# Eight value tiles in flight, queries loaded ahead of values, three early scores: a hybrid decoder layer on eight cores

## The chip, the cores and the metric

One Trainium2 chip, all 8 cores, one program on each and no exchange between them. The metric is the device time in microseconds of the slowest core; the time of a kernel is the median of its runs.

## The reference

One decoder layer over a sequence of 2048 tokens with 1024 features, all in float32.

```python
h = rmsnorm(x, norm_attn_g)
proj = h @ w_in                 # dq, dk, dv (512 each), sq, sk, sv (512 each)
# A: differential attention, 4 heads x 2 maps, partial rotary on dq and dk, causal
a = softmax(q1 k1) - lam * softmax(q2 k2);  d_out = rmsnorm(a @ dv) * (1 - lambda_init)
# B: stick-breaking attention, 8 heads, strictly causal
A[t, s] = sigmoid(z_ts) * prod_{s < j < t} (1 - sigmoid(z_tj));  s_out = rmsnorm(A @ sv)
x = x + concat(d_out, s_out) @ w_out
x = x + (silu(h2 @ w_gate) * (h2 @ w_up)) @ w_down      # h2 = rmsnorm(x, norm_ffn_g)
return rmsnorm(x, final_norm_g)
```

## The kernel before, in words

Each core projects keys and values for all 2048 tokens and queries for its own 256 (every eighth token), does attention for its own tokens and then the feed-forward part for them. Every product is done in three passes of float32r parts (high x high, high x low, low x high). The order of work on each engine is written out by hand; semaphores join the engines, and SP issues nearly all transfers from one queue, in order.

**Projection.** 40 units (`UNITS`) give queries and keys; unit `o` goes into PSUM bank `o % 6`, where banks 0 to 3 are the halves of the two `wide` tensors and 4 and 5 are `out_bank`. VectorE reads each bank in `scale(o)` (line 588, semaphore `scaled`). High and low parts go to scratch tensors in DRAM.

**Values.** `V_TILES` is 32: two groups of weights (stick, then differential) times 16 tiles of 128 tokens. `v_products(m, c)` (line 742) adds chunk `c` of 8 of the inner dimension to tile `m`: three products of 128x128 by 128x512. Tiles use four banks, `turn` 0 and 1 and `out_bank` 0 and 1, in turn. Tiles 0 to 3 are worked chunk by chunk, because the weights' parts (`v_hi` by ScalarE, line 474; `v_lo` by VectorE, line 614) are still being made as the last units pass; tiles 4 to 31 follow one after another, each when the copy of tile `m - 4` is done (`copy_v`, ScalarE, line 483, which waits for the store that last used its buffer). SP stores each tile (`store_v`, line 300), and behind some tiles calls `load_first`: after tile 20 the keys of head pairs 0 and 1, after tile 24 the third keys and two value loads, after tile 27 the first query and the third value load, after tile 28 the other queries. The rooms in SBUF of these loads are those of the normalised input of tokens that are done with.

**Seam and stick stage.** Attention goes in 48 steps, 24 for the sticks. In step `i`: `score` on TensorE (line 983) into `wide[i % 2]`, when `scan` `i - 2` has read it; `gate` on ScalarE (sigmoid, line 989); `scan` on VectorE (line 1149), a running product into `product[unit % 3]`, one unit being one or two steps; `differ` on GpSimd (line 1251) into `attn`; `turn` on TensorE three steps later (8 transposes, line 1015) into the `turn` banks; an evacuation on ScalarE (line 1079); `apply` on TensorE four steps later (16 products with the values, line 1030). `EARLY_STEPS` scores are put between the last value tiles, each with its gate. The rooms `product` and `attn` lie over the normalised input, so the first scan waits for all value products (`v_projected`). At time 5 VectorE also uses `g_mix`, which SP loads once all values are stored.

**Behind it** come the differential steps, the output product and the feed-forward stage, whose weight rooms reuse those of keys, values and queries.

Of the kernel before, what the change touches and what calls it, by code (L numbers as in the profile page):

```python
# [8 lines left out]
F32R = mybir.dt.float32r  # L9
# [3 lines left out]
ACT = mybir.ActivationFunctionType  # L13
# [3 lines left out]
P = 128  # L17
SEQ = 2048
D_MODEL = 1024
# [74 lines left out]

V_LOADS_AT = {UNITS - 2: (0, 1, 2, 3), UNITS: (4, 5), UNITS + 1: (6, 7)}
V_SPLITS_AT = {UNITS - 1: (0, 1), UNITS + 1: (2, 3), UNITS + 3: (4, 5)}
EARLY_STEPS = 2
MAGIC = 1.5 * 2 ** 23
PACKED = P + OWN // TOK_TILES

# [21 lines left out]
def project_programs(nc, ctx, C, D, base):  # L122
# [64 lines left out]

    bank = [C["wide"][i // 2][:, i % 2 * BLK:(i % 2 + 1) * BLK] for i in range(4)] + [held[:] for held in C["out_bank"]]
    sum_bank, col_bank = C["turn"]
    v_bank = C["turn"] + C["out_bank"]  # L190

    x_loaded = [sem(f"x_loaded{s}") for s in range(SUBS)]
    x_hi, x_lo, squared, added = sem("x_hi"), sem("x_lo"), sem("squared"), sem("added")
# [212 lines left out]
    def scalar(act, first_gate):  # L406
# [69 lines left out]
        def copy_v(m):  # L476
            act.wait_ge(v_projected, m + 1)
            if m < 4:
                act.wait_ge(scaled, UNITS)
            else:  # L480
                act.wait_ge(v_stored[m % 4], 16 * (m // 4))
            t = m % TOK_TILES
            act.activation(v_out[m % 4][:], v_bank[m % 4][:], ACT.Copy, scale=C["rstd_col"][:, TILES + t:TILES + t + 1]).then_inc(v_copied, 1)

        act.dma_start(C["g_attn"][:], D["g_attn"]).then_inc(g_loaded, 16)
        act.preload_act_table_set("trig_and_small")
# [204 lines left out]
    def tensor(pe, first_score):  # L691
        def unit(o):
            n, b = unit_at(o)
            hi, lo = (own_hi, own_lo) if b is None else (h_hi[b], h_lo[b])
            s, w = w_slot(LOAD_OF[o]), width_of(o)
            if o >= BANKS:

                pe.wait_ge(scaled, o - BANKS + 1)
            seg = OWN_SEG if b is None else b
            opens = o == min(u for u in range(UNITS) if unit_at(u)[1] == b)  # L700
            for c in range(KC):
                if c % 4 == 0:
                    pe.wait_ge(w_lo_made, 2 * LOAD_OF[o] + 1 + c // 4)
                if opens:
                    pe.wait_ge(x_lo, seg * KC + c + 1)
                for i, (w_part, h_part) in enumerate(((w_hi, hi), (w_lo, hi), (w_hi, lo))):
                    mm = pe.matmul(bank[o % BANKS][:, 0:w], w_part[s][:, c, :], h_part[:, c, :], start=(c == 0 and i == 0),  # L707
                                   stop=(c == KC - 1 and i == 2))
            mm.then_inc(projected, 1)

        def cols(g):

            if g == 0:
                pe.wait_ge(C["ones_set"], 1)
            else:
                pe.wait_ge(var_made, g)
            pe.wait_ge(added, (g + 1) * (KC - 1))
            for t in range(seg_width(g) // P):
                at_col = col_of(g).start + t
                mm = pe.matmul(col_bank[:, at_col:at_col + 1], seg_sum(g)[:, t * P:(t + 1) * P], C["ones"][:, 0:1], start=True, stop=True)  # L720
            mm.then_inc(summed, 1)

        def rows(g):

            tiles = seg_width(g) // P
            pe.wait_ge(diag_made, g + 1)
            if g:
                pe.wait_ge(row_made, g)
            pe.matmul(sum_bank[:, 0:seg_width(g)], C["ones"][:], diag_of(g)[:, 0:tiles, :], start=True, stop=True).then_inc(spread, 1)

        def v_products(m, c):
            group, t = divmod(m, TOK_TILES)
            b, cols = t // 4, slice(t % 4 * P, (t % 4 + 1) * P)
            if t == 0:
                pe.wait_ge(v_lo_made, group * KC + c + 1)
            if c == 0:

                pe.wait_ge(*(row_made, SEGS) if m < 4 else (v_copied, m - 3))
                if m in (2, 3):
                    pe.wait_ge(scaled, UNITS - 4)  # L740
            for i, (h_part, w_part) in enumerate(((h_hi, v_hi), (h_lo, v_hi), (h_hi, v_lo))):
                mm = pe.matmul(v_bank[m % 4][:], h_part[b][:, c, cols], w_part[c][:], start=(c == 0 and i == 0),  # L742
                               stop=(c == KC - 1 and i == 2))
            if group == 0 and t == TOK_TILES - 1 and c < KC - 1:
                mm.then_inc(v_used, 1)
            if c == KC - 1:
                mm.then_inc(v_projected, 1)

        for o in range(UNITS):
            unit(o)  # L750
            if o in COLS_AFTER:
                cols(COLS_AFTER[o])
            if o in ROWS_AFTER:
                rows(ROWS_AFTER[o])

        for c in range(KC):
            for m in range(4):
                v_products(m, c)
        for m in range(4, V_TILES):
            if V_TILES - m <= EARLY_STEPS:  # L760
                first_score(pe, m - (V_TILES - EARLY_STEPS))
            for c in range(KC):
                v_products(m, c)
# [97 lines left out]
def attention_programs(nc, ctx, C, D, M, base):  # L861
# [7 lines left out]
    at = lambda n, s, where, d=F32: nc.alloc_sbuf_tensor_at("a_" + n, s, d, offset=where)  # L869
    K = 1024  # L870
    k_st = [at(f"k{s}", [P, 2, SEQ], base + 16 * K * s, F32R) for s in range(K_RING)]
    v_sb = [at(f"v{s}", [P, TOK_TILES, COLS], base + 48 * K + 8 * K * s) for s in range(V_RING)]
    q_st = [at(f"q{s}", [P, 2, 2, OWN], base + 72 * K + 4 * K * s, F32R) for s in range(Q_RING)]
    union = base + 88 * K
    probs = [at(f"probs{s}", [P, 4, CHUNK], home) for s, home in enumerate([union + 16 * K * s for s in range(SETS)] + [base + 172 * K])]

    product = [at(f"product{s}", [P, SEQ + 8], union + 4 * (SEQ + 8) * s) for s in range(3)]
    attn_room = union + 12 * (SEQ + 8)
    attn = [at(f"attn{s}", [P, CHUNK], attn_room + 4 * CHUNK * s) for s in range(ATTN_RING)]
    assert attn_room + 4 * CHUNK * ATTN_RING <= base + 136 * K  # L880
# [24 lines left out]
    def load_k(sp, g):  # L905
        if g >= K_RING:
            sp.wait_ge(S["scored"], steps_through(g - K_RING))
        for i in range(2):
            for m in range(2):
                first = g * COLS + m * HEAD_DIM  # L910
                sp.dma_start(k_st[g % K_RING][i * HEAD_DIM:(i + 1) * HEAD_DIM, m, :].rearrange("r (b t) -> r b t", b=BLOCKS).bitcast(F32),
                             C["k_scr"][first:first + HEAD_DIM, :, i, :]).then_inc(k_loaded[g % K_RING], 16)
# [17 lines left out]
    def load_first(sp, m):  # L930

        if m == TOK_TILES + 4:
            for done, count in C["qk_stored"]:
                sp.wait_ge(done, count)
            load_k(sp, 0)
            load_k(sp, 1)
        if m == TOK_TILES + 8:
            for done in C["v_stored"]:
                sp.wait_ge(done, 16 * TOK_TILES // 4)
            load_k(sp, 2)  # L940
            load_v(sp, 0)
            load_v(sp, 1)
        if m == TOK_TILES + 11:
            load_q(sp, 0)
            load_v(sp, 2)
        if m == TOK_TILES + 12:
            for g in range(1, Q_RING):
                load_q(sp, g)

    def sync(sp):  # L950
        sp.dma_start(lambdas[:], D["lambdas"].partition_broadcast(P)).then_inc(S["lam_loaded"], 16)
# [169 lines left out]
    def vector(dve):  # L1121
# [7 lines left out]
        def room_of(s):  # L1129
            return s["c"] * CHUNK if s["t"] else CHUNK  # L1130

        def scan(s):

            i, held, at_col = s["i"], product[s["unit"] % 3], room_of(s)
            dve.wait_ge(S["gated"], i + 1)
            if i == 0:

                chain(dve.memset(zero, 0.0))
                dve.wait_ge(C["v_projected"], V_TILES)
                dve.wait_ge(C["masks_made"], 2)  # L1140
                for buf in product:
                    chain(dve.memset(buf[:, SEQ:SEQ + 1], 1.0))
            if s["opens"] and s["unit"] >= 3:
                dve.wait_ge(S["differed"], last_step_of_unit(s["unit"] - 3) + 1)
            begin, least = 1.0, C["strict"][:]
            if not s["opens"]:
                dve.wait_ge(S["scanned"], i)
                begin, least = held[:, CHUNK:CHUNK + 1], zero.to_broadcast([P, CHUNK])
            dve.tensor_tensor_scan(held[:, at_col:at_col + CHUNK][:, ::-1], z[i % 2][:][:, ::-1], least[:, ::-1], begin,  # L1149
                                   ALU.mult, ALU.max).then_inc(S["scanned"], 1)  # L1150
# [86 lines left out]
    def gpsimd(pool):  # L1237
# [6 lines left out]

        def differ(s):

            i, held, at_col = s["i"], product[s["unit"] % 3], s["c"] * CHUNK if s["t"] else CHUNK
            pool.wait_ge(S["scanned"], i + 1)
            if i >= ATTN_RING:
                pool.wait_ge(S["turned"], 2 * (i - ATTN_RING) + 2)  # L1250
            pool.tensor_tensor(attn[i % ATTN_RING][:], held[:, at_col + 1:at_col + CHUNK + 1], held[:, at_col:at_col + CHUNK], ALU.subtract)\  # L1251
                .then_inc(S["differed"], 1)
# [37 lines left out]
def ffn_programs(nc, ctx, C, D, M, base, out):  # L1290
# [1 line left out]
    sem = lambda n: ctx.enter_context(nc.semaphore("f_" + n))  # L1292
    at = lambda n, s, where, d=F32: nc.alloc_sbuf_tensor_at("f_" + n, s, d, offset=base + 1024 * where)

    w_raw = [at(f"wraw{s}", [P, D_MODEL], w) for s, w in enumerate((32, 36, 40, 44, 64, 68))]
    w_homes = (0, 8, 16, 24, 72, 80)
    w_hi = [at(f"whi{s}", [P, D_MODEL], w, F32R) for s, w in enumerate(w_homes)]
    w_lo = [at(f"wlo{s}", [P, D_MODEL], w + 4, F32R) for s, w in enumerate(w_homes)]
    x_own, y = at("xown", [P, KC, OWN], 48), at("y", [P, TILES, D_MODEL], 48)
# [437 lines left out]
```

## Time and profile before

| | |
|---|---|
| time, median of 3 runs | 802.31 us (802.03 to 804.35) |
| time of the profiled execution | 804.5 us |
| its span, slowest core (3) | 802.7 us |
| spans of the other cores | 793.7 to 801.8 us |
| TensorE busy | 757.3 us, 94% |
| VectorE, ScalarE, GpSimd busy | 432.7, 325.8, 143.5 us |
| moved by DMA | 125.77 MB, 157 GB/s |

The profile is that of core 3 unless a core is named; its times run from its first instruction. A product's row lasts longer than the distance to the next, since products overlap, so a loss on TensorE is best read from start to start. DVE is VectorE, ACT ScalarE, POOL GpSimd, PE TensorE, SPq the transfers that SP issues. The value stage runs from about 235 to 417 us, the stick stage from there to about 510.

### The profile page before, as it was taken

Reading aid. Unit: us, or ns where it says so; the run is one execution under the profiler, and the core shown is the slowest. Engines: PE = TensorE matmul, PEld = TensorE weight load, DVE = VectorE, ACT = ScalarE, POOL = GpSimd, SP = SyncE. Lnnn points to the kernel's source line nnn. Section 1 sums busy time; section 2 is a strip of 40 time slices with the busy share of each in tenths; the row PEclk is TensorE's granted clock in tenths of the full one; section 3 lists DMA queues with packets and bytes.
Section 4 is the critical chain, followed back from the end, with each engine's and each line's share of the span. In section 5 each row is a group of like instructions: output and inputs, shape, how many; then the busy total and the mean of one; then the engine's idle time right before and its main releaser. Section 6 shows DMA issues by size and latency. Waiting matters only on the chain.

```text
span 802.7 us, 11339 instructions; the slowest of 8 cores (793.7 to 802.7 us)
## 1 busy us (share of the span) xinstructions
PE 757.3 (94%) x4384; PEld 662.1 (82%) x4384; DVE 432.7 (54%) x587; ACT 325.8 (41%) x569; POOL 143.5 (18%) x130
## 2 busy tenths in 40 slices
PE   4999989999998999999979999998999999999997
PEld 2878768888886888888858998777889999999996
DVE  4686776446765000200018877788555665655654
ACT  5654463111123111311125666677654534434433
POOL 1244520133311000000006565201012000000000
PEclk9999988999999999999998999999999999999999
DMA  6637357343364711139964587675362565565521
GB/s 190 184 121 224 121 204 244 113 110 145 118 204 128 248 42 51 53 89 226 251 200 112 138 201 170 136 186 214 106 210 72 192 191 202 161 197 194 167 97 52
DMA packets 63749, 125.77 MB, mean 157 GB/s; under 512 B 6704, under 2 KB 26928, under 8 KB 63568
## 3 DMA queue, kind: packets, MB, share of 16 engines
q1 hardware_dynamic: 61552, 123.49, 51.7%
q10 hardware_dynamic: 2048, 1.41, 0.6%
q8 instruction: 35, 0.57, 0.3%
q0 software_dynamic: 96, 0.14, 0.1%
q14 instruction: 18, 0.15, 0.1%
HBM read 95.24 MB, written 28.61 MB: 154 GB/s over the span
## 4 chain that ended last, share of the span: by engine, by line
PE 54%; DVE 11%; issue 5%; DMA 5%; POOL 4%; ACT 3%; SPq 3%; DVEq 0%; ACTq 0%; POOLq 0%
PE turn L742 10%; PE out L742 9%; PE out L1625 8%; PE turn L1625 8%; PE wide L1400 7%; PE out L1030 5%; PE wide L983 4%; DMA p_swapped<-p_raw 2%; PE turn L1015 2%; SPq L277 2%; POOL p_swapped L381 1%; DVE p_out L609 1%; DVE p_raw L604 1%; PE wide L1409 1%; DMA p_wraw<-in_w_qk 1%
## 5 line engine op out<-in xcount | busy, mean ns | idle before, releaser
L707 PE MATMUL wide<-p_hhi,p_whi 128*128 128x512 f32 x184 | 74.9, 407 | 13.5 <-DVE p_wlo L552 8.7
L1434 DVE TENSOR_TENSOR f_wlo<-f_wraw,f_whi 128x1024 fp32r<-128x1024 f32 x66 | 77.3, 1220 | 11.0 <-ACT f_whi L1430 11.0
L1251 POOL TENSOR_TENSOR a_attn<-a_product 128x1024 f32<-128x1024 f32 x24 | 45.4, 1893 | 200.9 <-DVE a_product L1149 200.9
L1030 PEld LDWEIGHTS out<-a_v,a_attnt 128*128 128x128 f32 x576 | 71.1, 195 | 6.5 <-issue 3.4
L707 PE MATMUL wide<-p_hhi,p_wlo 128*128 128x512 f32 x184 | 72.9, 396 | 0.0
L707 PE MATMUL wide<-p_hlo,p_whi 128*128 128x512 f32 x184 | 72.9, 396 | 0.0
L1030 PE MATMUL out<-a_v,a_attnt 128*128 128x64 f32 (+1 forms) x576 | 70.3, 276 | 2.3 <-ACT a_attnt L1079 1.2
L983 PE MATMUL wide<-a_k,a_q 128*128 128x512 f32 x192 | 59.0, 435 | 11.8 <-ACT a_probs L1071 5.8
L457 ACT ACTIVATE p_out<-p_raw 128x512 fp32r<-128x512 f32 (+1 forms) x40 | 23.2, 586 | 113.0 <-DVE p_raw L604 89.2
L1430 ACT ACTIVATE f_whi<-f_wraw 128x1024 fp32r<-128x1024 f32 x66 | 65.1, 1043 | 0.0
L707 PEld LDWEIGHTS wide<-p_hhi,p_whi 128*128 128x128 f32 x184 | 35.3, 192 | 23.4 <-DVE p_wlo L552 8.7
L742 PE MATMUL turn<-p_vhi,p_hhi 128*128 128x512 f32 x128 | 50.0, 391 | 3.4 <-DVE p_vlo L614 3.4
L1079 ACT ACTIVATE a_attnt<-turn 128x512 f32<-128x512 f32 x72 | 39.2, 597 | 32.9 <-PE turn L1015 32.9
L983 PEld LDWEIGHTS wide<-a_k,a_q 128*128 128x128 f32 x192 | 34.7, 200 | 21.2 <-issue 16.4
L1625 PE MATMUL turn<-f_h2hi,f_whi 128*128 128x256 f32 x176 | 50.0, 284 | 0.3 <-DVE f_h2lo L1515 0.3
L1625 PE MATMUL out<-f_h2hi,f_whi 128*128 128x256 f32 x176 | 49.9, 283 | 0.0
L742 PE MATMUL out<-p_vhi,p_hhi 128*128 128x512 f32 x128 | 49.8, 389 | 0.0
L742 PE MATMUL turn<-p_vhi,p_hlo 128*128 128x512 f32 x128 | 49.8, 389 | 0.0
L742 PE MATMUL turn<-p_vlo,p_hhi 128*128 128x512 f32 x128 | 49.8, 389 | 0.0
L1625 PE MATMUL out<-f_h2lo,f_whi 128*128 128x256 f32 x176 | 49.8, 283 | 0.0
L1625 PE MATMUL out<-f_h2hi,f_wlo 128*128 128x256 f32 x176 | 49.8, 283 | 0.0
L742 PE MATMUL out<-p_vhi,p_hlo 128*128 128x512 f32 x128 | 49.8, 389 | 0.0
(188 smaller groups left out, 1826.7 us busy)
## 6 DMA issues: line engine op xcount, KB each, us to landing
k_scratch<-p_out SPq DMA_DIRECT2D x32, 512.0 KB, 3.8
a_k<-k_scratch SPq DMA_DIRECT2D x32, 512.0 KB, 9.9
f_wraw<-in_w_gate SPq DMA_DIRECT2D x22, 512.0 KB, 3.5
f_wraw<-in_w_up SPq DMA_DIRECT2D x22, 512.0 KB, 5.0
f_wraw<-in_w_down SPq DMA_DIRECT2D x22, 512.0 KB, 5.0
p_xraw<-in_x_all SPq DMA_DIRECT2D x16, 512.0 KB, 5.3
v_scratch<-p_vout SPq DMA_DIRECT2D x32, 256.0 KB, 2.0
a_v<-v_scratch SPq DMA_DIRECT2D x8, 1024.0 KB, 6.7
```

Source lines behind the costliest of these rows:

```text
L277: sp.dma_start(swap_room(o)[to:to + ROT, 0:width_of(o)], raw[o % 2][source:source + ROT, 0:width_of(o)])\
L457: act.activation(out_hi[o % 2][:, 0:w], raw[o % 2][:, 0:w], ACT.Copy).then_inc(out_hi_made, 1)
L707: mm = pe.matmul(bank[o % BANKS][:, 0:w], w_part[s][:, c, :], h_part[:, c, :], start=(c == 0 and i == 0), stop=(c == KC - 1 and i == 2))
L742: mm = pe.matmul(v_bank[m % 4][:], h_part[b][:, c, cols], w_part[c][:], start=(c == 0 and i == 0), stop=(c == KC - 1 and i == 2))
L983: mm = pe.matmul(out, query, keys, start=part == 0, stop=part == 1)
L1030: mm = pe.matmul(o_bank[n % 2][:, cols], attn_t[2 * (u["u"] % 2) + half][:, j * P:(j + 1) * P], v_sb[g % V_RING][:, u["c"] * CHUNK_TILES + ...
L1079: act.activation(attn_t[2 * (u["u"] % 2) + half][:], turn_bank[half][:], ACT.Copy).then_inc(S["evacuated"], 1)
L1251: pool.tensor_tensor(attn[i % ATTN_RING][:], held[:, at_col + 1:at_col + CHUNK + 1], held[:, at_col:at_col + CHUNK], ALU.subtract)\
L1400: mm = pe.matmul(z[t][:, cols], left, right[:, cols], start=False, stop=last and i == 2)
L1430: eng.activation(w_hi[q % RING][:], w_raw[q % RING][:], ACT.Copy).then_inc(S["w_hi"], 1)
L1434: dve.tensor_tensor(w_lo[q % RING][:], w_raw[q % RING][:], w_hi[q % RING][:].bitcast(F32), ALU.subtract).then_inc(S["w_lo"], 1)
L1625: mm = pe.matmul(into, w[slot][:, chunk], h[:, c, :], start=(c == 0 and i == 0), stop=(c == KC - 1 and i == 2))
```

## The change

1. Value tiles 0 to 7 are open at the same time. Tiles 4 to 7 take the four halves of the `wide` tensors, each once `scale` has read the projection result that lay there. Order: chunks 0 to 3 for tiles 0 to 3, chunks 0 to 3 for tiles 4 to 7, chunks 4 and 5 for all eight, chunks 6 and 7 tile by tile. From tile 8 on, four banks are used as before.
2. Behind tile 24 SP issues the first query, the third keys and the other queries; behind tile 27 the three value loads. Queries now lie at 48 to 64 KB and values at 64 to 88 KB of the work area, where it was values 48 to 72 and queries 72 to 88; two weight buffers of the feed-forward stage move with them.
3. The first unit's product has a room of its own at 184 KB, clear of the normalised input. The first two scans no longer wait for the value products; that wait moves to scan 2 on VectorE and to the first `differ` on GpSimd. `EARLY_STEPS` goes from 2 to 3.

```diff
-EARLY_STEPS = 2
+EARLY_STEPS = 3
...
-    v_bank = C["turn"] + C["out_bank"]
+    v_banks = C["turn"] + C["out_bank"] + bank[0:4]
+    v_bank_of = lambda m: v_banks[m if m < 8 else m % 4]
...
         def v_products(m, c):
-            if t == 0:
+            if t == 0 or m == 4:
                 pe.wait_ge(v_lo_made, group * KC + c + 1)
             if c == 0:
-                pe.wait_ge(*(row_made, SEGS) if m < 4 else (v_copied, m - 3))
-                if m in (2, 3):
-                    pe.wait_ge(scaled, UNITS - 4)
+                if m < 2:
+                    pe.wait_ge(row_made, SEGS)
+                elif m < 8:
+                    pe.wait_ge(scaled, UNITS - 4 if m < 4 else UNITS - 7 + m)
+                else:
+                    pe.wait_ge(v_copied, m - 3 if m >= 12 else m - 7)
...
-        for c in range(KC):
+        for c in range(4):
             for m in range(4):
                 v_products(m, c)
-        for m in range(4, V_TILES):
+        for m in range(4, 8):
+            for c in range(4):
+                v_products(m, c)
+        for c in (4, 5):
+            for m in range(8):
+                v_products(m, c)
+        for m in range(8):
+            for c in (6, 7):
+                v_products(m, c)
+        for m in range(8, V_TILES):
...
-    v_sb = [at(f"v{s}", [P, TOK_TILES, COLS], base + 48 * K + 8 * K * s) for s in range(V_RING)]
-    q_st = [at(f"q{s}", [P, 2, 2, OWN], base + 72 * K + 4 * K * s, F32R) for s in range(Q_RING)]
+    v_sb = [at(f"v{s}", [P, TOK_TILES, COLS], base + 64 * K + 8 * K * s) for s in range(V_RING)]
+    q_st = [at(f"q{s}", [P, 2, 2, OWN], base + 48 * K + 4 * K * s, F32R) for s in range(Q_RING)]
...
+    first_product = at("firstproduct", [P, SEQ + 8], base + 184 * K)
+    product_of = lambda unit: product[(unit - 1) % 3] if unit else first_product
...
         if m == TOK_TILES + 8:
+            load_q(sp, 0)
             load_k(sp, 2)
-            load_v(sp, 0)
-            load_v(sp, 1)
-        if m == TOK_TILES + 11:
-            load_q(sp, 0)
-            load_v(sp, 2)
-        if m == TOK_TILES + 12:
             for g in range(1, Q_RING):
                 load_q(sp, g)
+        if m == TOK_TILES + 11:
+            for g in range(V_RING):
+                load_v(sp, g)
...
         def scan(s):
-            i, held, at_col = s["i"], product[s["unit"] % 3], room_of(s)
+            i, held, at_col = s["i"], product_of(s["unit"]), room_of(s)
             dve.wait_ge(S["gated"], i + 1)
             if i == 0:
                 chain(dve.memset(zero, 0.0))
+                dve.wait_ge(C["masks_made"], 2)
+                chain(dve.memset(held[:, SEQ:SEQ + 1], 1.0))
+            if s["unit"] == 1 and s["opens"]:
                 dve.wait_ge(C["v_projected"], V_TILES)
-                dve.wait_ge(C["masks_made"], 2)
                 for buf in product:
                     chain(dve.memset(buf[:, SEQ:SEQ + 1], 1.0))
-            if s["opens"] and s["unit"] >= 3:
+            if s["opens"] and s["unit"] >= 4:
...
         def differ(s):
+            if i == 0:
+                pool.wait_ge(C["v_projected"], V_TILES)
             pool.wait_ge(S["scanned"], i + 1)
...
-    w_raw = [at(f"wraw{s}", [P, D_MODEL], w) for s, w in enumerate((32, 36, 40, 44, 64, 68))]
-    w_homes = (0, 8, 16, 24, 72, 80)
+    w_raw = [at(f"wraw{s}", [P, D_MODEL], w) for s, w in enumerate((32, 36, 40, 44, 80, 84))]
+    w_homes = (0, 8, 16, 24, 64, 72)
```

## Rows read from the trace of the kernel before

**Rows 1.** spans of the cores (core: span, mean granted TensorE clock)
```profile
core 0: 801.8 us, clock 0.985
...
core 3: 802.7 us, clock 0.984
```

**Rows 2.** waits of TensorE, 225 to 265 us (total, times, longest)
```profile
PE turn L742 <- DVE p_vlo L614: 3.4, 2, 3.1
```

**Rows 3.** chain that ended last, 255 to 300 us (start, us, what)
```profile
272.14 10.88 PE out L742 x48
```

**Rows 4.** time line of TensorE, opening of the values (start, us, instruction, [idle before])
```profile
235.37 0.39 PE L742 MATMUL turn<-p_vhi,p_hhi 128*128 128x512 f32 x1
...
249.52 0.50 PE L742 MATMUL turn<-p_vhi,p_hhi 128*128 128x512 f32 x1 [3.12 <-DVE p_vlo L614]
...
261.10 0.39 PE L742 MATMUL turn<-p_vhi,p_hhi 128*128 128x512 f32 x1
```

**Rows 5.** time line of VectorE at the opening
```profile
248.78 1.29 DVE L614 TENSOR_TENSOR p_vlo<-p_vraw,p_vhi 128x512 fp32r<-128x512 f32 x2
249.99 0.69 DVE L588 TENSOR_TENSOR p_raw<-wide,p_rstdrow 128x512 f32<-128x512 f32 x1
```

**Rows 6.** time line of TensorE at the seam
```profile
404.51 1.16 PE L983 MATMUL wide<-a_k,a_q 128*128 128x512 f32 x4 [1.81 <-issue]
...
417.08 0.39 PE L742 MATMUL out<-p_vlo,p_hhi 128*128 128x512 f32 x1
420.37 1.17 PE L983 MATMUL wide<-a_k,a_q 128*128 128x512 f32 x4 [2.91 <-DVE a_product L1149]
422.83 2.05 PE L983 MATMUL wide<-a_k,a_q 128*128 128x512 f32 x4 [1.28 <-DVE a_product L1149]
...
430.90 1.19 PE L983 MATMUL wide<-a_k,a_q 128*128 128x512 f32 x4
431.92 1.89 PE L1030 MATMUL out<-a_v,a_attnt 128*128 128x64 f32 x16
433.65 1.04 PE L1015 MATMUL turn<-ident_sb,a_attn 128*128 128x128 f32 x8
434.45 1.18 PE L983 MATMUL wide<-a_k,a_q 128*128 128x512 f32 x4
```

**Rows 7.** time line of SP's queue of transfers at the seam
```profile
381.02 11.59 SPq L928 DMA_DIRECT2D a_v<-v_scratch  x1
...
396.62 2.77 SPq L920 DMA_DIRECT2D a_q<-q_scratch  x4
...
420.30 0.33 SPq L954 DMA_DIRECT2D g_mix<-in_g_mix  x1
```

**Rows 8.** transfers issued 398.8 to 399.4 us (KB each, us to landing)
```profile
a_q<-q_scratch SPq DMA_DIRECT2D x1, 128.0 KB, 5.6
```

**Rows 9.** time line of VectorE at the seam
```profile
417.94 2.29 DVE L1149 TENSOR_TENSOR_SCAN a_product<-wide,strict 128x1024 f32<-128x1024 f32 x1
```

**Rows 10.** TensorE by stretch (length, busy, granted clock, DMA share, GB/s)
```profile
404.00:406.00 2.00, 1.49 (x7) 1.00 1.13 326
...
426.00:427.00 1.00, 1.00 (x5) 0.50 0.00 0
```

**Rows 11.** transfers issued at 381.0 us
```profile
a_v<-v_scratch SPq DMA_DIRECT2D x1, 1024.0 KB, 18.7
```

**Rows 12.** time line of GpSimd at the seam
```profile
420.31 1.89 POOL L1251 TENSOR_TENSOR a_attn<-a_product 128x1024 f32<-128x1024 f32 x1 [168.71 <-DVE a_product L1149]
```

**Rows 13.** core 0, line 742 (count, min/median/max ns, first to last start)
```profile
L742 PE MATMUL turn<-p_vhi,p_hhi x48: 389/389/723, 234.3 to 292.4; 128*128 128x512 f32 x48
```

**Rows 14.** core 0, time line of TensorE at the seam
```profile
428.26 1.18 PE L983 MATMUL wide<-a_k,a_q 128*128 128x512 f32 x4
```

**Rows 15.** time line of TensorE, differential stage
```profile
561.11 1.46 PE L983 MATMUL wide<-a_k,a_q 128*128 128x512 f32 x4 [1.92 <-ACT a_probs L1071]
```

**Rows 16.** the mixing gain's load at the seam
```profile
DMA to landing us min/median/max: 3.5/3.5/3.5
```

More of the change, by code:

```diff
@@ L482, in copy_v @@
             t = m % TOK_TILES
-            act.activation(v_out[m % 4][:], v_bank[m % 4][:], ACT.Copy, scale=C["rstd_col"][:, TILES + t:TILES + t + 1]).then_inc(v_copied, 1)
+            act.activation(v_out[m % 4][:], v_bank_of(m)[:], ACT.Copy, scale=C["rstd_col"][:, TILES + t:TILES + t + 1]).then_inc(v_copied, 1)
         act.dma_start(C["g_attn"][:], D["g_attn"]).then_inc(g_loaded, 16)
@@ L733, in v_products @@
             b, cols = t // 4, slice(t % 4 * P, (t % 4 + 1) * P)
-            if t == 0:
+            if t == 0 or m == 4:
                 pe.wait_ge(v_lo_made, group * KC + c + 1)
             if c == 0:
-                pe.wait_ge(*(row_made, SEGS) if m < 4 else (v_copied, m - 3))
-                if m in (2, 3):
-                    pe.wait_ge(scaled, UNITS - 4)
+                if m < 2:
[4 more added lines that the diff above has]
+                    pe.wait_ge(v_copied, m - 3 if m >= 12 else m - 7)
             for i, (h_part, w_part) in enumerate(((h_hi, v_hi), (h_lo, v_hi), (h_hi, v_lo))):
-                mm = pe.matmul(v_bank[m % 4][:], h_part[b][:, c, cols], w_part[c][:], start=(c == 0 and i == 0),
+                mm = pe.matmul(v_bank_of(m)[:], h_part[b][:, c, cols], w_part[c][:], start=(c == 0 and i == 0),
                                stop=(c == KC - 1 and i == 2))
@@ L1245, in differ @@
         def differ(s):
-            i, held, at_col = s["i"], product[s["unit"] % 3], s["c"] * CHUNK if s["t"] else CHUNK
+            i, held, at_col = s["i"], product_of(s["unit"]), s["c"] * CHUNK if s["t"] else CHUNK
+            if i == 0:
+                pool.wait_ge(C["v_projected"], V_TILES)
             pool.wait_ge(S["scanned"], i + 1)
```

## The prediction

> **What bounds the kernel now.** I read first the spans of all cores: core 3 ends last at 802.7 us, core 0 next at 801.8 us [rows 1]. The cores exchange nothing, so the time is that of the core that ends last, and a gain on one core alone moves the end only to the next. Then I read the page's slices, where TensorE is full nearly everywhere; so what can be won is its holes, and the change touches three places with holes: the opening of the value products, the first score, and the seam between values and attention.
>
> The opening: between 225 and 265 us TensorE waits 3.4 us in two pieces for low halves of the value weights [rows 2]. The better measure is from start to start. 48 value products take 10.88 us, 0.2267 each or 5.44 per tile [rows 3]. Four tiles of 24 products should take 21.76 us; from the first product at 235.37 to the first of the fifth tile at 261.10 it is 25.73 [rows 4], so 3.97 us are lost. The order is chunk by chunk over four tiles, one chunk lasts 2.72 us, and the halves of chunks 4 to 7 are made later than that pace asks for: those of 4 and 5 at 248.78 [rows 5], when the products want chunk 4 at 235.37 + 4 x 2.72 = 246.25.
>
> The first score, between tiles 29 and 30 (counted from 0), starts after a wait of 1.81 us that is labelled "issue" [rows 6]. What the profile shows arriving then is the first query load: its issues run from 396.62 to 399.39 [rows 7], and one issued at the end of that stretch takes 5.6 us to land [rows 8], so about 404.4, against the score at 404.51. Start to start the loss is about 2.0 us, since the products before it stopped at 402.54 (the 26th tile after 261.10).
>
> The seam: the last value product starts at 417.08, so the next could start at T = 417.31. The third score starts at 420.37 (3.06 lost), the fourth at 422.83 (2.46 later, of which 1.02 is the third's own work and 1.44 lost) [rows 6]. The cause stands on VectorE: the first scan waits for the end of all value products, because it writes over their room, and starts at 417.94 [rows 9]. From 422.83 to the sixth score at 430.90 the same work that in the steady stage is 1.02 (score) + 0.80 (turn) + 1.02 + 1.73 (apply) + 0.80 = 5.37 takes 8.07: 2.70 us are the granted clock, 0.50 in 426 to 427, the lower level of 1.2 GHz [rows 6, 10]. From the sixth score on TensorE goes step by step without a hole.
>
> **The change, part by part.**
>
> *Eight tiles open.* Removed: the 3.97 us. Chunks 0 to 3 now run for tiles 0 to 7 (21.76 us) before chunk 4 is wanted, at 235.37 + 21.76 = 257.1, while its half is ready by about 249.5 [rows 5]; chunk 6 is wanted 10.9 us later still, and the wait for it showed only 0.3 us at the old place. New: tiles 4 to 7 use the wide banks, so each waits until one of the last four projection results has been read. The last of them is read from 249.99, done by 250.7 [rows 5]; tile 7 wants its bank at 235.37 + 10.88 + 3 x 2.72 = 254.4. So it costs nothing, with 3.7 us of cover; without it, each us late is a us. Tiles 8 to 11 wait for copies 0 to 3, and tile 0 is complete 9.5 us before tile 8 begins, since the last chunk pairs last 1.36 us per tile. The number of products is the same.
>
> *Queries before values.* Moved on SP's queue: the four issues of the first query go from behind tile 27 to behind tile 24, ahead of the third key load; twelve more query issues follow, the three value loads go behind tile 27. Sixteen query issues and four of keys at about 0.69 us (four in 2.77 [rows 7]) are 14 us, from about 372 to 386, and end before tile 27 is copied at 388. The stores of tiles 25 and 26 stand behind them on SP; the copies that need their buffers back are those of 29 and 30, over 10 us later. Removed: the 2.0 us before the first score. It is now at 235.37 + 29 x 5.44 = 393.1, about 18 us after the query is issued; landings range from 5.6 [rows 8] to 18.7 us, the longest [rows 11], so the loss that stays is between 0 and 0.7; I take 0, as nothing but keys is ahead of it. The values are first needed at 416.5 (below), 28 us after their issue, against the 18.7. One value load held SP for 11.59 us while two megabytes were ahead of it [rows 7]; as long a hold from 389 ends near 402, before the last store is asked for at 413.
>
> *Three early scores, first product in its own room.* Scans 0 and 1 run while tiles 29 to 31 do, and cost TensorE nothing. A score between tiles takes about 0.96 us (1.00 from 404.51). So the value stage ends at T' = 235.37 + 32 x 5.44 + 2.9 = 412.35. Counted from T': score 3 at 0, its buffer free; GpSimd's first difference waits for the end of the products, starts about 0.3 and takes 1.89 [rows 12], so the turn starts at 2.3, a new hole of 1.3; VectorE's scan 2 starts at 0.63, as 417.94 did after T, and ends at 2.92; score 4 from 3.1; apply at 4.1 (value load needed here), turn at 5.9, score 5 at 6.7. Scan 3 follows scan 2 and ends near 5.3, in time for score 5. So the sixth score starts at 419.0 in place of 430.90.
>
> *Sum on core 3:* 3.97 + 2.0 + 3.06 + 1.44 + 2.70 - 1.3 = 11.9 us, which is 430.90 - 419.0. Core 0 by the same two readings: first value product at 234.3, sixth score at 428.26 [rows 13, 14]; new sixth score 234.3 + 174.1 + 2.9 + 6.7 = 418.0, a gain of 10.3, end at 791.5. Core 3 would end at 790.8; the other six, worked out in the same way, end earlier than core 0. So the end moves from 802.7 to 791.5, by 11.2. The profiled execution took 804.5, which makes 793.3; the median of the runs is 2.2 lower, 802.31, which makes **791.1 us**.
>
> *Clock at the new hole.* It fell after 2.91 idle, 1.02 work and 1.44 idle; after 1.92 idle elsewhere four score products took 1.46 in place of 1.2 [rows 15], so it fell there too; after the 1.81 before the first score it stayed at 1.00 [rows 10]. A hole of 1.3 is below all of these: I take no fall, and 2.7 us as the upper bound.
>
> *GpSimd beside VectorE.* Difference and scan now start together at T'. Before, the first difference (420.31) lay beside the scan from 420.33 and took its usual 1.89 us [rows 12], so I charge nothing. The Trainium skill, SBUF — State Buffer, section "Who interferes with whom", says that the two engines share a port pair as an exclusive lock for the whole instruction, though not for a VectorE operation with at most one SBUF input; a scan that reads its gate from PSUM is of that kind. If the lock held all the same, the turn would start 2.6 us later, and the sum would be 9.3 by that in place of 11.9.
>
> *The rest.* The feed-forward rooms that move change no wait: each is in the ring place of the same last user. The mixing gain is loaded after the last store: issued 2.99 after T [rows 7] and landing 3.5 later [rows 16], so T' + 6.5; VectorE wants it after scan 4, near T' + 7.7, and TensorE has about a us more to spare.
>
> **The rivals.**
> *The clock falls at the new hole.* For: two holes of 2 to 3 us did it. Against: 1.81 did not. It gives back up to 2.7: 793.8.
> *A seam wait of one to three us stays or appears* (the lock above, the gain load, a query still late): 792 to 794. Against: each has cover in the rows.
> *The time is given back behind the seam*, no change: that would need the stick stage to be paced by scan and difference. A scan takes 2.3 and a difference 1.9 of a step of 3.55 us, and TensorE has no hole between 430.90 and 434.45 [rows 6, 12]; this gives 802 and is unlikely.
> *Slower:* the value loads, now last of 7 megabytes, come so late that the first apply waits. To lose, they must land later than T' + 4.1 + 11.2 = 427.7, that is 39 us after their issue, twice the 18.7 [rows 11]; at 45 us it would be 808.
>
> **How the numbers follow.** Forecast (gain 10 to 12.5): 0.70. Clock: 0.12. Seam waits: 0.10. Given back: 0.05. Slower: 0.03. From the first three, faster is 0.92; same (within 0.3%, 2.4 us, about what a measurement of this kernel can tell from no change) is 0.05, slower 0.03. The range is 789.0 (core 0 also at core 3's gain, and a us) to 795.0 (clock and a us of waits).
>
> **What would show it.** Right: no wait for the value weights' halves after 235 us; value products without a hole from there but for three scores; first score near 393 with no wait; score 3 directly behind the last product; one hole of about 1.3 us ahead of the first turn; granted clock 1.00 through 412 to 425; score 5 about 6.7 after the last product. Wrong: a wait on the banks of tiles 4 to 7, on a value load at the first apply, on the gain load, or a clock of 0.50 at the seam; or a new hole of TensorE later in the stick stage.

## The result: faster by 1.3%, and the profile after

The changed kernel takes 0.9873 of the time before (95% interval 0.9834 to 0.9912), 10.2 us less, where 11.2 was forecast. Its profiled execution took 792.19 us against 804.5 (forecast 793.3), and that is also the median of the three executions that are compared (forecast 791.1). Executions in which one die's clock was lowered are left out of all comparisons. Two later timings of the same kernel on other chips gave 0.9841 (0.981 to 0.9873) and 0.9872 (0.9842 to 0.9901).

Spans of the cores (span, mean granted clock), which answer to [rows 1]:

```profile
core 0: 789.0 us, clock 0.988
...
core 4: 789.6 us, clock 0.992
...
core 7: 790.4 us, clock 0.992
```

Core 7 ends last, with cores 0, 3 and 4 within 2 us of it; no single core carries the end. TensorE's only wait from 225 to 440 us on core 7, which answers to [rows 2]:

```profile
PE turn L1028 <- POOL a_attn L1268: 1.1, 1, 1.1
```

The waits for the weights' halves and for the first query are gone; one hole is left. TensorE's time line there (start, us, instruction, idle before), for [rows 4] and [rows 6]:

```profile
234.73 0.39 PE L746 MATMUL turn<-p_vhi,p_hhi 128*128 128x512 f32 x1
...
392.49 1.07 PE L996 MATMUL wide<-a_k,a_q 128*128 128x512 f32 x4
...
405.18 1.07 PE L996 MATMUL wide<-a_k,a_q 128*128 128x512 f32 x4
...
411.53 1.07 PE L996 MATMUL wide<-a_k,a_q 128*128 128x512 f32 x4
413.71 1.09 PE L1028 MATMUL turn<-ident_sb,a_attn 128*128 128x128 f32 x8 [1.12 <-POOL a_attn L1268]
414.61 1.16 PE L996 MATMUL wide<-a_k,a_q 128*128 128x512 f32 x4
...
418.14 1.18 PE L996 MATMUL wide<-a_k,a_q 128*128 128x512 f32 x4
```

From the first value product at 234.73 to the first score are 157.76 us, which is 29 tiles of 5.44: no hole. (Scores are numbered from 0.) The third, score 2, follows 12.69 later, two tiles and twice 0.91. Score 3 starts where the last value product leaves off, and distances "behind the last value product" are counted from there: score 4 starts at 3.08, score 5 at 6.61. From the first value product to score 5 all eight cores take 183.4 us; before, the three cores nearest the end took 195.5 (core 3), 193.9 (core 0) and 194.2 (core 7). The clock in that stretch (length, busy, clock, DMA share, GB/s), for [rows 10]:

```profile
412.00:414.00 2.00, 0.88 (x6) 1.00 0.35 134
414.00:416.00 2.00, 2.00 (x17) 1.00 0.50 126
```

VectorE and GpSimd at the seam, for [rows 9] and [rows 12]:

```profile
395.98 2.29 DVE L1164 TENSOR_TENSOR_SCAN a_firstproduct<-wide,strict 128x1024 f32<-128x1024 f32 x1
400.98 2.35 DVE L1164 TENSOR_TENSOR_SCAN a_firstproduct<-wide,a_firstproduct,small 128x1024 f32<-128x1024 f32 x1 [2.71 <-ACT wide L1002]
...
412.17 2.29 DVE L1164 TENSOR_TENSOR_SCAN a_product<-wide,strict 128x1024 f32<-128x1024 f32 x1
...
419.05 0.43 DVE L1230 TENSOR_SCALAR g_mix<-g_mix 128x512 f32<-128x512 f32 x1
```

```profile
411.77 3.74 POOL L1268 TENSOR_TENSOR a_attn<-a_firstproduct 128x1024 f32<-128x1024 f32 x2 [160.99 <-PE out L746]
```

Scans 0 and 1 now lie 16 and 11 us ahead of scan 2, under the value tiles. The first difference starts 0.24 behind the end of the products, beside scan 2; two differences take 3.74, 1.87 each, and the scan 2.29 as elsewhere, so neither slowed the other. SP's queue, for [rows 7]:

```profile
372.14 2.34 SPq L935 DMA_DIRECT2D a_q<-q_scratch  x4
...
377.42 8.19 SPq L935 DMA_DIRECT2D a_q<-q_scratch  x12
...
388.32 11.06 SPq L943 DMA_DIRECT2D a_v<-v_scratch  x3
...
414.54 0.33 SPq L967 DMA_DIRECT2D g_mix<-in_g_mix  x1
```

The first query goes out at 372.14, 20 us ahead of its score; three value loads hold SP for 11.06 us from 388.32; the gain goes out at 414.54.

### The profile page after: what moved, and what is told of

Its sections match the earlier page's. It is cut to its first block, busy times and chain, and to the rows that moved or that the text cites. A ratio compares the mean times of both kernels' runs of the same rounds, so it can differ in the third digit from the quotient of the medians.

```text
span 790.4 us, 11340 instructions; the slowest of 8 cores (783.2 to 790.4 us)
## 1 busy us (share of the span) xinstructions
PE 751.4 (95%) x4384; PEld 658.1 (83%) x4384; DVE 433.3 (55%) x588; ACT 326.0 (41%) x569; POOL 142.6 (18%) x130
## 4 chain that ended last, share of the span: by engine, by line
PE 70%; DVE 5%; ACT 3%; issue 3%; DMA 2%; POOL 1%; ACTq 0%; DVEq 0%; POOLq 0%
PE out L746 10%; PE turn L746 10%; PE wide L708 8%; PE out L1642 8%; PE turn L1642 8%; PE wide L1417 8%; PE out L1043 5%; PE wide L996 4%; PE out L708 3%; PE wide L746 3%; PE turn L1028 2%; PE wide L1426 1%; DVE wide L1174 1%; DMA p_wraw<-in_w_qk 1%; DVE small L1176 1%
## 5 line engine op out<-in xcount | busy, mean ns | idle before, releaser
L996 PE MATMUL wide<-a_k,a_q 128*128 128x512 f32 x192 | 54.9, 411 | 6.0 <-ACT a_probs L1084 6.0
L1642 PE MATMUL turn<-f_h2lo,f_whi 128*128 128x256 f32 x176 | 49.8, 283 | 0.0
L1642 PE MATMUL turn<-f_h2hi,f_wlo 128*128 128x256 f32 x176 | 49.8, 283 | 0.0
L1268 POOL TENSOR_TENSOR a_attn<-a_product 128x1024 f32<-128x1024 f32 x22 | 41.6, 1894 | 28.0 <-DVE a_product L1164 28.0
L996 PEld LDWEIGHTS wide<-a_k,a_q 128*128 128x128 f32 x192 | 32.9, 189 | 14.4 <-issue 9.7
L746 PE MATMUL turn<-p_vhi,p_hhi 128*128 128x512 f32 x112 | 43.6, 389 | 0.0
L746 PE MATMUL turn<-p_vhi,p_hlo 128*128 128x512 f32 x112 | 43.6, 389 | 0.0
L746 PE MATMUL turn<-p_vlo,p_hhi 128*128 128x512 f32 x112 | 43.6, 389 | 0.0
## 6 DMA issues: line engine op xcount, KB each, us to landing
a_k<-k_scratch SPq DMA_DIRECT2D x32, 512.0 KB, 10.1
```

The costliest lines, as they stand in the source:

```text
L746: mm = pe.matmul(v_bank_of(m)[:], h_part[b][:, c, cols], w_part[c][:], start=(c == 0 and i == 0), stop=(c == KC - 1 and i == 2))
L996: mm = pe.matmul(out, query, keys, start=part == 0, stop=part == 1)
L1642: mm = pe.matmul(into, w[slot][:, chunk], h[:, c, :], start=(c == 0 and i == 0), stop=(c == KC - 1 and i == 2))
```

## The experiments

Ratios are to the kernel before on the same chip, with 95% intervals; 0.1% is 0.8 us. Three chips were used, each with its own runs of the kernel before: one for `tiles_only`, `queries_only`, `queries_late` and `after_again`; one for `two_scores`, `long_hole`, `fill_hole` and `after_third`; one for `seam_old`, `tiles_old`, `fill_again` and `values_later`. On the third the changed kernel itself was not run, so the distance to it goes there by its ratios on the other two, 0.9841 and 0.9872. The seam's part alone on the kernel before was not run.

### Each part alone, and the swap undone

*The eight tiles alone* (`tiles_only`), the kernel before with

```diff
+    v_banks = C["turn"] + C["out_bank"] + bank[0:4]
-        for c in range(KC):
+        for c in range(4):
             for m in range(4):
                 v_products(m, c)
```

and the rest of that part. Expected:

> The kernel before with the eight open tiles alone; two early scores, old loads, old seam. If the parts add up, the loss of 4.0 to 4.8 us at the opening goes and the time falls by about as much. My theory: not all of it. The first query's arrival is set by transfers that were full in those slices, so the first score, wanted 4 us earlier, waits longer: of the 4 us, 2 to 4 are given back there and the kernel gains 0.5 to 2.5 us; the wait ahead of the first score grows from 0.3 to 1.8 us to 3 to 6 us. Rival: SP's whole order moves with the copies, the query comes 4 us earlier too, and the gain is 4 us.

Measured: 0.9938 (0.991 to 0.9967), 5.0 us. My theory fell, and the rival held. Core 5, which ended last, TensorE at the first score and SP's queries:

```profile
399.31 1.07 PE L996 MATMUL wide<-a_k,a_q 128*128 128x512 f32 x4
...
415.07 2.04 PE L996 MATMUL wide<-a_k,a_q 128*128 128x512 f32 x4 [2.90 <-DVE a_product L1162]
```

```profile
376.02 12.60 SPq L941 DMA_DIRECT2D a_v<-v_scratch  x2
...
392.63 2.55 SPq L933 DMA_DIRECT2D a_q<-q_scratch  x4
```

No core waits for its query: the first score starts 30 tiles of 5.44 behind the first value product on all eight. The first query goes out at 392.63, where it was 396.62 [rows 7]: the loads on SP start when tile 24 is copied, the whole order moves with it, and the old waits of 0.3 to 1.8 us (on four cores) go too. The seam is as it was.

*The order of loads alone* (`queries_only`):

```diff
         if m == TOK_TILES + 8:
+            load_q(sp, 0)
             load_k(sp, 2)
-            load_v(sp, 0)
-            load_v(sp, 1)
```

> The kernel before with only the order of loads and the rooms of queries and values changed. The wait ahead of the first score goes on every core. By the sum that is 2.0 us on core 3 and 0.5 on cores 0 and 7, so the end moves by 0.5 to 1.5 us only. Rival: the later value loads reach the first apply (needed at about 428) late, and the time stays or rises.

Measured: 0.9972 (0.9945 to 1.0), 2.2 us and barely told from nothing. The wait ahead of the first score is gone on all eight cores and no apply waits for values. The first score of core 3, which ended last:

```profile
403.72 1.07 PE L981 MATMUL wide<-a_k,a_q 128*128 128x512 f32 x4
```

*The change with the old loads* (`queries_late`):

```diff
         if m == TOK_TILES + 8:
-            load_q(sp, 0)
             load_k(sp, 2)
+            load_v(sp, 0)
+            load_v(sp, 1)
+        if m == TOK_TILES + 11:
+            load_q(sp, 0)
```

> The changed kernel with the old order of loads and the old rooms: eight tiles, first product's room and three early scores stay. The first score is then wanted near 393, while the query is issued only behind tile 27 and lands near 400: a wait of 5 to 9 us ahead of the first score, and a clock at 0.50 behind it, so 6 to 10 us slower than the changed kernel, 793 to 801. Rival: the swap is worth only the 0.5 to 2 us that the profile before shows, and this kernel is within 2 us of the changed one.

Measured: 0.9943 (0.9916 to 0.997), beside 0.9841 for the changed kernel on that chip: 8 us slower, in the span expected. TensorE of core 0:

```profile
397.85 2.04 PE L998 MATMUL wide<-a_k,a_q 128*128 128x512 f32 x4 [5.44 <-issue]
...
405.86 1.07 PE L998 MATMUL wide<-a_k,a_q 128*128 128x512 f32 x4
```

```profile
398.00:400.00 2.00, 2.00 (x5) 0.50 1.06 303
...
402.00:404.00 2.00, 2.00 (x10) 1.00 0.84 253
```

The first score waits 5.44 us (3.4 to 5.7 over the cores), and behind it the clock is 0.50 for some 3 us, so that the next score comes 8.01 later in place of 6.35 (8.0 to 9.1 over the cores). `tiles_only` has the old order too, and no such wait: what makes it here is the third early score, which is wanted a tile earlier. The swap is worth some 2 us by itself and 8 beside that score.

*The changed kernel again* (`after_again`), unchanged. Expected:

> The changed kernel once more, on this chip: 11 us below the kernel before (10 to 12.5), no wait for weights' halves, one hole of about 1.1 us at the seam, granted clock 1.00 there. Rival: a part of the first gain was the draw of that run, and it is below 9 us here.

Measured: 0.9841 (0.981 to 0.9873), 12.8 us, just above the span expected and uncertain by 2.5; the same seam on every core.

### The seam: two scores, no room, a shorter and a longer hole

*Two early scores* (`two_scores`):

```diff
-EARLY_STEPS = 3
+EARLY_STEPS = 2
```

> The changed kernel with two early scores in place of three; the first product's own room stays. My theory: the room does nearly all, because scans 0 and 1 are done either way. Behind the last value product score 2 and score 3 run, the hole ahead of the first turn shrinks to about 0.3 us, but scan 2 can start only after gate 2, at 2.3 us, so score 4 waits 1.6 us; the sixth score comes 8.3 us after the last value product in place of 6.6, less the 0.9 that score 2 no longer takes before it: 0.7 us slower than the changed kernel. Rival: the third early score is what the seam's gain hangs on, 3 us or more slower, with a clock at 0.50.

Measured: 0.9899 (0.9873 to 0.9925) beside 0.9872: 2.2 us between the middles, though the intervals overlap. Cores 4 and 3:

```profile
414.21 1.09 PE L1028 MATMUL turn<-ident_sb,a_attn 128*128 128x128 f32 x8 [0.21 <-POOL a_attn L1268]
416.98 1.17 PE L996 MATMUL wide<-a_k,a_q 128*128 128x512 f32 x4 [1.68 <-DVE a_product L1164]
...
420.51 1.18 PE L996 MATMUL wide<-a_k,a_q 128*128 128x512 f32 x4
```

```profile
416.65 1.17 PE L996 MATMUL wide<-a_k,a_q 128*128 128x512 f32 x4 [1.68 <-DVE a_product L1164]
...
422.14 2.06 PE L996 MATMUL wide<-a_k,a_q 128*128 128x512 f32 x4
```

```profile
416.00:418.00 2.00, 1.35 (x8) 1.00 0.59 223
418.00:420.00 2.00, 2.00 (x12) 0.52 0.00 0
```

The holes are about those expected, 0.21 and 1.68 us on all cores. On cores 1, 2, 4 and 6 score 5 comes 8.5 us behind the last value product, as worked out (8.3). On cores 0, 3, 5 and 7 the clock fell behind the hole (0.52 on core 3) and it comes after 10.1 to 10.5. So my theory held on half of the cores and the rival's clock on the other half. Less the 0.91 of the score moved, the third early score is worth 1 us where the clock holds, and 2.6 to 3 where it keeps the clock from falling. Beside `seam_old` below, the room does most of the seam's gain where the clock holds, and about half where it falls.

*A longer hole* (`long_hole`):

```diff
-                pe.wait_ge(S["differed"], u["u"] + 1)
+                pe.wait_ge(S["differed"], max(u["u"] + 1, 2))
```

> The changed kernel with a longer hole: the first turn waits for the second difference too, which ends 1.9 us later, so the hole is 3.0 us in place of 1.1. If the granted clock falls after a hole of that length, as it did after 2.9 and 1.9 us in the kernel before, the loss is 1.9 plus up to 2.7: 3 to 4.6 us against the changed kernel, with 0.50 in the rows. Rival: the clock stays, and it costs 1.9.

Measured: 0.9918 (0.9894 to 0.9941) beside 0.9872, 3.7 us. Cores 0 and 3:

```profile
414.71 1.97 PE L1028 MATMUL turn<-ident_sb,a_attn 128*128 128x128 f32 x8 [2.97 <-POOL a_attn L1268]
416.33 1.97 PE L996 MATMUL wide<-a_k,a_q 128*128 128x512 f32 x4
...
420.66 1.17 PE L996 MATMUL wide<-a_k,a_q 128*128 128x512 f32 x4
```

```profile
411.63 1.09 PE L1028 MATMUL turn<-ident_sb,a_attn 128*128 128x128 f32 x8 [2.96 <-POOL a_attn L1268]
...
416.01 1.18 PE L996 MATMUL wide<-a_k,a_q 128*128 128x512 f32 x4
```

The same hole of 2.97 us lowered the clock on six cores (score 5 at 9.9 to 10.0) and not on cores 3 and 7 (8.4). A hole of 1.12 lowered it on none of the 24 core records of the three profiles of the changed kernel. Where the clock fell behind the longer hole, that cost 1.5 to 1.6 us on top of it.

*The seam as before* (`seam_old`), eight tiles and loads kept:

```diff
-EARLY_STEPS = 3
+EARLY_STEPS = 2
-            i, held, at_col = s["i"], product_of(s["unit"]), room_of(s)
+            i, held, at_col = s["i"], product[s["unit"] % 3], room_of(s)
```

> The changed kernel without the seam's part: eight tiles and queries first, but two early scores and the first product back in the shared room, so that the first scan waits for the value products. By the sum the seam is worth 3.06 + 1.44 + 2.70 - 1.3 = 5.9 us on core 3 and 5.2 on core 0: this is 5 to 6 us slower than the changed kernel, the sixth score 13 us behind the last value product, the clock at 0.50 there. Rival: with the holes of the opening gone the clock does not fall at the seam, and it is 3 us slower only.

Measured: 0.9924 (0.9895 to 0.9954), 4 to 7 us slower than the changed kernel. On core 1 it is the old picture:

```profile
415.86 2.04 PE L994 MATMUL wide<-a_k,a_q 128*128 128x512 f32 x4 [2.90 <-DVE a_product L1160]
...
425.45 1.16 PE L994 MATMUL wide<-a_k,a_q 128*128 128x512 f32 x4
```

Score 5 comes 12.4 to 13.3 us behind the last value product, over the eight cores, and the clock falls on all, so the rival fell; less 6.61 and the 0.91 of the score moved, the seam is worth 4.9 to 5.8 us.

*The eight tiles undone* (`tiles_old`):

```diff
-        for c in range(4):
+        for c in range(KC):
             for m in range(4):
                 v_products(m, c)
```

> The changed kernel without the eight open tiles: queries first, the first product's room and three early scores stay. If the opening is worth what it lost, 4.0 us on core 3 and up to 4.8 on others, this is 4 to 5 us slower than the changed kernel, with waits for the weights' halves back, and everything behind shifted as a block. Rival: the opening's gain was paid by a wait elsewhere, and it is within 2 us of the changed kernel.

Measured: 0.9919 (0.9884 to 0.9953), 4 to 6 us slower than the changed kernel. Core 0 waits again, in one piece:

```profile
PE turn L742 <- DVE p_vlo L614: 3.8, 1, 3.8
```

```profile
250.00:252.00 2.00, 2.00 (x5) 0.50 0.66 267
...
256.00:258.00 2.00, 2.00 (x10) 1.00 1.10 236
```

From the first value product to the first score it now takes 1.3 to 7.2 us more than 157.76, over the cores, and 6.4 or more on the five that end last. On core 0 it is 6.8, of which 3.8 are the wait and most of the rest the clock, 0.50 behind it. Behind the first score everything is shifted as a block: score 5 still comes 6.6 us behind the last value product on all cores. The opening is worth what it lost, and more than the 4 to 5 us expected, where the hole takes the clock with it.

*The hole filled* (`fill_hole`, and on another chip `fill_again`):

```diff
+    first_attn = at("firstattn", [P, CHUNK], base + 152 * K)
+    attn_of = lambda i: attn[i % ATTN_RING] if i else first_attn
...
-            if i == 0:
+            if i == 1:
                 pool.wait_ge(C["v_projected"], V_TILES)
...
-            if s["unit"] == 1 and s["opens"]:
-                dve.wait_ge(C["v_projected"], V_TILES)
-                for buf in product:
+            if s["unit"] in (1, 2) and s["opens"]:
+                dve.wait_ge(C["v_projected"], V_TILES - 3 if s["unit"] == 1 else V_TILES)
+                for buf in product[0:1] if s["unit"] == 1 else product[1:3]:
...
-                    pe.wait_ge(C["v_copied"], V_TILES)
+                    pe.wait_ge(C["v_copied"], V_TILES - 2)
```

and a wait for all copies in the first apply.

> The changed kernel with the hole ahead of the first turn taken away: the first difference goes to a room of its own (the raw value weights', long read), so it no longer waits for the value products; the second unit's product, whose room lies over tokens done after tile 28, is opened before the last tile; the first turn waits for the copies of the two tiles in its banks only. If the hole of 1.1 us is on the path, the sixth score comes 5.4 us after the last value product in place of 6.6, and the kernel is 1.1 to 1.3 us faster than the changed one. Rival: the stick stage takes it back, as VectorE's block with the mixing gain then waits for its load or the seventh score for its scan, and the gain is below 0.4.

> The changed kernel without the hole ahead of the first turn, once more on this chip: sixth score 5.4 us behind the last value product, no hole at the seam, ratio to the kernel before between 0.982 and 0.987, that is 1 us below the changed kernel's. Rival: 0.987 or more, no gain that can be told from the changed kernel.

> The changed kernel beside these three, for the differences of one us: sixth score 6.6 us after the last value product, hole of 1.1 us, ratio to the kernel before 0.983 to 0.988.

Measured: 0.986 (0.9833 to 0.9887) beside the changed kernel's 0.9872 (`after_third`), and 0.9837 (0.981 to 0.9864) on the other chip. Core 5 of the first:

```profile
411.77 1.08 PE L998 MATMUL wide<-a_k,a_q 128*128 128x512 f32 x4
412.68 1.04 PE L1030 MATMUL turn<-ident_sb,a_firstattn 128*128 128x128 f32 x8
413.48 1.17 PE L998 MATMUL wide<-a_k,a_q 128*128 128x512 f32 x4
...
417.15 1.18 PE L998 MATMUL wide<-a_k,a_q 128*128 128x512 f32 x4
```

On all sixteen core records score 5 comes 5.4 us behind the last product in place of 6.6, with no hole. So 1.2 us are gone at the seam on every core, and the ratio's middle is lower by 1.0; but the intervals overlap, so it is likely and not shown that it beats the changed kernel in time. On nine of the sixteen VectorE then stands 0.3 to 2.4 us before the gain's load, on none of the eight of `after_third`; on core 0 of the first, with the longest of these waits, score 7 comes 3.9 us after score 6 in place of 3.55. So the rival's mechanism is there as well, at a third of a us on that core.

### How much cover the values have

`values_later`, the three value loads behind tile 30:

```diff
-        if m == TOK_TILES + 11:
+        if m == TOK_TILES + 14:
             for g in range(V_RING):
                 load_v(sp, g)
```

> The changed kernel with the three value loads three tiles later, behind tile 30. The first apply, 4.1 us behind the last value product, still finds its values if they land in 8 us; I expect no wait there. What is late is SP: three loads hold it some 11 us from about 406, so the last store and the load of the mixing gain behind it come about 5 us later, and VectorE's block at time 5 waits: 2 to 4 us slower than the changed kernel. Rivals: the values themselves are late, a wait at the first apply; or nothing is late and the time stays.

Measured: 0.9962 (0.9935 to 0.9989), 7 to 10 us slower than the changed kernel: what waits is as expected, by how much is not. Core 3, the last to end, TensorE, VectorE and SP:

```profile
430.77 1.62 PE L996 MATMUL wide<-a_k,a_q 128*128 128x512 f32 x3 [6.84 <-DVE a_product L1164]
```

```profile
427.35 0.43 DVE L1230 TENSOR_SCALAR g_mix<-g_mix 128x512 f32<-128x512 f32 x1 [9.76 <-DMA g_mix<-in_g_mix]
```

```profile
404.91 6.44 SPq L943 DMA_DIRECT2D a_v<-v_scratch  x3
411.39 4.01 SPq L301 DMA_DIRECT2D v_scratch<-p_vout  x1
...
419.14 0.33 SPq L967 DMA_DIRECT2D g_mix<-in_g_mix  x1
```

The first apply does not wait. The last store takes 7.7 us to land behind the three megabytes instead of 2.0, the gain's load, which waits for it, goes out at 419.14 and takes 8.2 instead of 3.4, and VectorE stands 9.76 us before the gain, so that a score waits 6.84 (2.7 to 6.8 over the cores). I had counted SP's hold (11 us expected, 6.4 here) and not the slow landings. The Trainium skill, DMA: Bandwidth & Descriptors, "Queues, rings and completion order", says that each DMA engine takes the descriptors of one ring in order; the store's 7.7 against 2.0 us agrees.

## Why the prediction was right, and where it fell short, point by point

*Opening*: right. No wait for the halves, none for the banks of tiles 4 to 7; alone it gave 5.0 us, the opening's term and the query's wait, which went with it. One thing was not named: on core 0 of the kernel before the loss at the opening, 4.4 us from start to start, is more than the wait of 2.5, because the clock fell there too, as it does on core 0 of `tiles_old`. The sum had it, since it was made from start to start; the prediction named only the late halves as its cause.

*Queries first*: right in place; its size is not settled (2.0 in the sum for core 3; alone 2.2 us measured, uncertain by as much, where 0.5 to 1.5 was expected). What the sum did not say is that the three parts are not independent. Taken away one at a time they cost 4 to 6 us (opening), 8 (swap) and 4 to 7 (seam), together more than the 10 to 13 that the change gains: without the swap the third early score makes a wait of 3.4 to 5.7 us, where the kernel before has 1.8 at most. A sum of the parts, each read from the kernel before, does not show that. One row was read short: the value load that held SP for 11.59 us had two megabytes of keys ahead of it and another value load of one; three loads together held SP 11.06 us in the changed kernel, against the hold of that size that was forecast.

*The seam*: right to about a tenth of a us. The turn was to start at 2.3 behind the products and started at 2.18; score 4 at 3.1 (3.08), score 5 at 6.7 (6.61). The new hole is 1.12 as the trace counts idle time.

*The clock*: right in outcome, while the argument was weaker than it looked. It leaned on one wait of 1.81 us, on one core, that left the clock at 1.00. In the runs a hole of 1.68 (with one of 0.21 and a turn ahead of it) lowered it on four of eight cores and one of 2.97 on six of eight, so that single record may have been luck. That the clock holds behind 1.12 is shown by the 24 records, not by the prediction's rows.

*GpSimd beside VectorE*: right for the pair in question, 3.74 us for two differences under a scan.

*Cover for the values and the gain*: right. The gain was to go out and land by 6.5 behind the products; issued at 414.54, 3.4 us to land, it makes 6.4, and VectorE took it at 7.5 (forecast 7.7). The prediction gave it little cover, 1.2 us and about one more, and in `values_later` it goes while the values' own holds.

*The end*: 11.2 us forecast, 10.2 by the ratio (7.1 to 13.3), 12.3 between the two profiled executions. The 12.3 come apart on the cores that end last, core 3 before and core 7 after: the stretch from the first value product to score 5 is 12.1 us shorter, the first value product comes 0.6 earlier, and from score 5 to the end it takes 372.3 us in place of 371.8 (373.3 on core 7 before). On core 0 the stretch is 10.5 shorter, where 10.3 was forecast. So nothing was given back behind the seam. That the total lies within 1.1 us of the forecast is in part the draw: core 0 was to end last, at 791.5; it ended at 789.0, and core 7 last, at 790.4. When a core's projection stage ends varies by more than 1 us between executions (core 4's first value product came at 234.04 before and at 235.45 after), and the sum has no term for that.

## What to carry to other kernels

Before a wait is removed, ask what the next consumer down the line will then want earlier: a load that was nearly in time becomes a wait as soon as the work ahead of it gets faster. When a hole can't be removed, keep it short: the holes of 1.68 and 2.97 us made here cost another 1.5 to 2.0 us in clock, on some cores and not on others. Ask of each load what it waits for, and not only how large it is: here the gain's load of 512 KB, which waits for the last store, ran out of cover before the value loads of 1 MB each did.

## What the runs showed that I had not expected

VectorE's product of two SBUF operands, 128x128 (line 1233), took 1.86 us while GpSimd was making differences and 0.29 while GpSimd was idle; core 7 of the changed kernel and core 3 of `values_later`, with the other seven cores of each alike:

```profile
419.52 1.86 DVE L1233 TENSOR_TENSOR lam_prod<-lambdas_sb 128x128 f32<-128x128 f32 x1
```

```profile
427.81 0.29 DVE L1233 TENSOR_TENSOR lam_prod<-lambdas_sb 128x128 f32<-128x128 f32 x1
```

The Trainium skill, SBUF — State Buffer, "Who interferes with whom", says that such an operation, unlike the scan with one SBUF operand, is shut out while a GpSimd operation that reads SBUF holds the shared ports; the two rows agree, and so do the scans. It costs nothing here: the scores behind it on core 7 still follow at 3.55 us.
